# The input projection's causal convolution reads each product in its PSUM bank, without a padded copy in SBUF

**Profile.** How to read it: one execution, slowest core, us unless ns; L and a number is a source line. 1 busy time by engine, 2 the same in 40 slices (tenths; PEclk the granted TensorE clock), 3 DMA queues, 4 the chain that set the end, 5 groups by cost and what they waited for, 6 DMA issues and landing times. The chain is left out here.

```text
span 1576.3 us, 24386 instructions
## 1 busy us (share of the span) xinstructions
PE 1451.7 (92%) x9414; PEld 857.0 (54%) x9414; DVE 690.3 (44%) x1459; ACT 355.5 (23%) x744; POOL 249.9 (16%) x323
## 2 busy tenths in 40 slices
PE   8999888999799999797999979988999989979996
PEld 6788668887546445343454457874543433424442
DVE  3889838731523344233344258134333432323334
ACT  3766455220410111011111030123111111101111
POOL 5779606200100000000000000001000000000000
PEclk9999999899899999898999988998999999989999
DMA  7669362039299999999999965397999999999994
GB/s 277 214 187 242 120 180 82 2 112 397 98 375 423 423 422 424 421 424 423 419 423 423 412 258 201 110 400 280 419 425 420 424 422 424 423 423 423 424 421 182
DMA packets 105968, 512.44 MB, mean 325 GB/s; under 512 B 37220, under 2 KB 42404, under 8 KB 68732
## 3 DMA queue, kind: packets, MB, share of 16 engines
q1 hardware_dynamic: 96028, 481.81, 77.3%
q0 software_dynamic: 9824, 29.05, 4.9%
HBM read 508.92 MB, written 17.10 MB: 334 GB/s over the span
## 5 line engine op out<-in xcount | busy, mean ns | idle before, releaser
L2041 DVE TENSOR_TENSOR e_ac<-e_sl,banks 128x256 f32<-128x256 f32 x54 | 22.8, 421 | 410.5 <-ACT e_sl L1959 410.5
L1832 PE MATMUL banks<-upper,e_xgT 128*64 128x512 f32 (+1 forms) x880 | 197.2, 619 | 2.4 <-DMA upper<-in_moe_gate_up 2.2
L327 PE MATMUL banks<-hT,dense_ring 128*128 128x272 f32 x768 | 186.0, 401 | 5.1 <-DMA dense_ring<-in_w_in 5.1
L1420 POOL DMA_INDIRECT x_xg<-rows_dram,x_idx x54 | 53.8, 996 | 829.5 <-DVE x_idx L1412 823.4
L327 PEld LDWEIGHTS banks<-hT,dense_ring 128*128 128x128 f32 x768 | 148.2, 194 | 39.5 <-DMA dense_ring<-in_w_in 5.1
L1832 PE MATMUL banks<-dense_ring,e_xgT 128*64 128x512 f32 (+1 forms) x288 | 136.0, 628 | 35.7 <-issue 35.7
L1832 PE MATMUL banks<-experts,e_xgT 128*64 128x512 f32 (+1 forms) x720 | 160.9, 609 | 2.1 <-DMA experts<-in_moe_gate_up 1.2
L1959 ACT ACTIVATE e_sl<-banks 128x256 f32<-128x256 f32 x54 | 20.8, 385 | 498.4 <-PE banks L1832 498.4
L1832 PEld LDWEIGHTS banks<-upper,e_xgT 128*64 128x64 f32 (+1 forms) x880 | 65.5, 132 | 91.1 <-issue 91.1
L1852 PE MATMUL banks<-x_sg,route_consts 128*128 128x272 f32 x432 | 104.4, 393 | 0.5 <-DVE acc L2028 0.5
L1850 PE MATMUL banks<-route_consts,x_sg 128*128 128x512 f32 x216 | 97.6, 594 | 0.8 <-DVE acc L2025 0.8
(11 more groups left out here) (455 smaller groups left out, 2119.2 us busy)
## 6 DMA issues: line engine op xcount, KB each, us to landing
upper<-in_moe_gate_up SPq DMA_DIRECT2D x45, 2048.0 KB, 28.4
experts<-in_moe_gate_up SPq DMA_DIRECT2D x36, 2048.0 KB, 27.7
upper<-in_moe_down SPq DMA_DIRECT2D x43, 1024.0 KB, 26.7
experts<-in_moe_down SPq DMA_DIRECT2D x43, 1024.0 KB, 26.8
dense_ring<-in_moe_down SPq DMA_DIRECT2D x38, 1024.0 KB, 25.8
dense_ring<-in_moe_gate_up SPq DMA_DIRECT2D x18, 2048.0 KB, 20.8
dense_ring<-in_w_in SPq DMA_DIRECT2D x47, 512.0 KB, 4.9
upper<-in_moe_gate_up SPq DMA_DIRECT2D x20, 1024.0 KB, 16.4
```

The lines of the kernel that those rows point to most:

```text
L327: mm = pe.matmul(ps[g % 4][:, 0:T], slot[:, n % SLOTS_IN, c, :], hT[:, c, :], start=(c == 0), stop=(c == DC - 1))
L1420: pool.indirect_dma_start(out=ex["xg"][:, i % 2, :], out_offset=None, in_=mem["rows_dram"], in_offset=bass.IndirectOffsetOnAxis(ap=ex["idx ...
L1832: mm = pe.matmul(gub[e * n:(e + 1) * n, :], xgT[:, i % 2, c, e * n:(e + 1) * n], gate_up_weights(mem, j)[:, c, :], start=(c == 0), stop=(c ...
L2041: dve.tensor_tensor(ac[:], sl[:], gub[:, FF:], ALU.mult).then_inc(mul, 1)
```

**Old kernel.**

| what | value |
|---|---|
| time, median of 3 runs | 1575.53 us (1571.62 to 1586.13) |
| the profiled execution: its own time | 1578.2 us |
| the profiled execution: span | 1576.3 us |
| PE busy, whole span | 1451.7 us (92%) |
| DVE busy, whole span | 690.3 us (44%) |
| ACT busy, whole span | 355.5 us (23%) |
| POOL busy, whole span | 249.9 us (16%) |
| L382 ACT COPY, bank to `cin`, x32 | 12.3 us, 385 ns each |
| L497 DVE taps 1 and 2, x64 | 58.7 us, 916 ns each |
| L499 DVE tap 3, x32 | 27.7 us, 864 ns each |

**Task.**

```python
def _causal_dwconv(x, w):
    # y_t = sum_j w[j] x_{t-K+1+j}, K = 4, zeros before the first position
    k, c = w.shape
    return lax.conv_general_dilated(
        x, w[:, None, :].astype(x.dtype), window_strides=(1,), padding=[(k - 1, 0)],
        dimension_numbers=('NWC', 'WIO', 'NWC'), feature_group_count=c)

proj = jnp.einsum('bld,dc->blc', h, w_in)
gate_a, x_a, qkv, z, beta_logit, decay_logit = jnp.split(proj, AB_SPLITS, axis=-1)
xa = _causal_dwconv(x_a, conv_w) + conv_b.astype(x_a.dtype)
qkv = jax.nn.silu(_causal_dwconv(qkv, gdn_conv_w)).astype(f32).reshape(bsz, seq, 3, GDN_HEADS, GDN_HEAD_DIM)
q = _l2norm(qkv[:, :, 0])
k = _l2norm(qkv[:, :, 1])
```

**Modification.** The buffers `cin`, their zero columns and the copy into them are gone. ACT now reads the product in its bank and writes the newest tap (which needs no shift, so all 272 positions) into the result; DVE adds the three older taps from the same bank, each to the positions that it reaches (271, 270 and 269 of them). A bank with a convolved product is thus free when DVE has added its last tap, where it was free when ACT had copied it; a bank with any other product is free as before.

```diff
+    copied_at = sorted([place(n) for n in range(N) if n not in conv_at] + [4])
+    conv_places = [place(n) for n in conv_at]
...
-        cin = view(low, 2 * DC * STATES + STEP * 2 * S5_TILES, 4, T + CONV - 1)
...
             @block.tensor
             def _(pe):
+                def bank_free(g):
+
+                    if g - 4 in conv_places:
+                        pe.wait_ge(conv_done, conv_places.index(g - 4) + 1)
+                    else:
+                        pe.wait_ge(evacuated, copied_at.index(g - 4) + 1)
...
-                        pe.wait_ge(evacuated, 1)
+                        bank_free(4)
...
                     if g >= 4:
-                        pe.wait_ge(evacuated, g - 3)
+                        bank_free(g)
...
                         if n in conv_at:
-                            cs = conv_at.index(n)
-                            if cs >= 4:
-
-                                act.wait_ge(conv_done, cs - 3)
-                            act.copy(cin[:, cs % 4, CONV - 1:], src).then_inc(evacuated, 1)
-                            act.wait_ge(evacuated, place(n) + 1)
+                            tap = CONV - 1
                             if m < 24:
-                                act.activation(qkv[:, m, :], cin[:, cs % 4, 0:T], ACT.Identity,
-                                               scale=conv_w[:, m, 0:1]).then_inc(started, 1)
+                                act.activation(qkv[:, m, :], src, ACT.Identity,
+                                               scale=conv_w[:, m, tap:tap + 1]).then_inc(started, 1)
                             else:
-                                act.activation(xa[:, m - 32, :], cin[:, cs % 4, 0:T], ACT.Identity,
-                                               scale=conv_w[:, m - 8, 0:1], bias=conv_b[:, m - 32:m - 31]).then_inc(started, 1)
+                                act.activation(xa[:, m - 32, :], src, ACT.Identity,
+                                               scale=conv_w[:, m - 8, tap:tap + 1], bias=conv_b[:, m - 32:m - 31]).then_inc(started, 1)
...
             @block.vector
             def _(dve):
                 step = Chain(dve, conv_step)
-                dve.memset(cin[:, :, 0:CONV - 1], 0.0).then_inc(pads_zero, 1)
-                dve.wait_ge(pads_zero, 1)
...
-                    src, dst = cin[:, cs % 4, :], qkv[:, m, :] if m < 24 else xa[:, m - 32, :]
-                    w = lambda j: conv_w[:, m if m < 24 else m - 8, j:j + 1]
+                    src, dst = ps[place(n) % 4], qkv[:, m, :] if m < 24 else xa[:, m - 32, :]
+                    w = lambda j: conv_w[:, m if m < 24 else m - 8, CONV - 1 - j:CONV - j]
                     for j in (1, 2):
-                        step.done(dve.scalar_tensor_tensor(out=dst, in0=src[:, j:j + T], scalar=w(j), in1=dst,
+                        step.done(dve.scalar_tensor_tensor(out=dst[:, j:], in0=src[:, 0:T - j], scalar=w(j), in1=dst[:, j:],
                                                            op0=ALU.mult, op1=ALU.add))
-                    dve.scalar_tensor_tensor(out=dst, in0=src[:, 3:3 + T], scalar=w(3), in1=dst,
+                    dve.scalar_tensor_tensor(out=dst[:, 3:], in0=src[:, 0:T - 3], scalar=w(3), in1=dst[:, 3:],
                                              op0=ALU.mult, op1=ALU.add).then_inc(conv_done, 1)
```

More of the change, by code:

```diff
@@ L233, in in_projection @@
         started = sem("conv_started")
-        proj_done, evacuated, pads_zero = sem("proj_done"), sem("proj_evacuated"), sem("pads_zero")
+        proj_done, evacuated = sem("proj_done"), sem("proj_evacuated")
         conv_done, conv_step, silu_done = sem("conv_done"), sem("conv_step"), sem("silu_done")
@@ L366, in _ @@
                 s5_sines(act, sines, angles, smem)
-                act.wait_ge(pads_zero, 1)
                 act.wait_ge(loaded, 48)
@@ L493, in _ @@
                     dve.wait_ge(started, cs + 1)
-                    src, dst = cin[:, cs % 4, :], qkv[:, m, :] if m < 24 else xa[:, m - 32, :]
-                    w = lambda j: conv_w[:, m if m < 24 else m - 8, j:j + 1]
+                    src, dst = ps[place(n) % 4], qkv[:, m, :] if m < 24 else xa[:, m - 32, :]
+                    w = lambda j: conv_w[:, m if m < 24 else m - 8, CONV - 1 - j:CONV - j]
                     for j in (1, 2):
-                        step.done(dve.scalar_tensor_tensor(out=dst, in0=src[:, j:j + T], scalar=w(j), in1=dst,
+                        step.done(dve.scalar_tensor_tensor(out=dst[:, j:], in0=src[:, 0:T - j], scalar=w(j), in1=dst[:, j:],
                                                            op0=ALU.mult, op1=ALU.add))
-                    dve.scalar_tensor_tensor(out=dst, in0=src[:, 3:3 + T], scalar=w(3), in1=dst,
+                    dve.scalar_tensor_tensor(out=dst[:, 3:], in0=src[:, 0:T - 3], scalar=w(3), in1=dst[:, 3:],
                                              op0=ALU.mult, op1=ALU.add).then_inc(conv_done, 1)
                     if n == 4:
-                        dve.wait_ge(evacuated, 5)
+                        dve.wait_ge(evacuated, copied_at.index(4) + 1)
                         dve.tensor_scalar(s0, logit, hp[decay_rows, 1:2], None, ALU.add).then_inc(decay_in, 1)
```

**Effect.** New time over old: 0.9941, so faster.

The kernel after takes 1568.16 us (median of 20 runs, 1563.82 to 1576.27); the kernel before 1576.7 us (20 runs, the three of the table of before among them, 1568.12 to 1590.81). The medians lie 8.5 us apart. The ratio over all runs is 0.9941, 95% interval 0.9926 to 0.9956, or 9.3 us less (1576.7 x 0.0059; 6.9 to 11.7 us by the interval). The profiled execution spans 1565.5 us, where that of before spanned 1576.3 us.

What follows compares the result with a forecast made beforehand. PE was taken to bound the input projection. Idle time and slower matmuls, 4.12 + 2.29 + 0.55 = 6.96 us, made 7.4 us with the copy's 0.4 us, giving 1568 us, range 1560 to 1577 us.

Steps and rivals of the forecast that it cites:

- The copies: Input projection: of 32 copies of 0.39 us on ACT, only the last lies on the path; about 0.4 us gained.
- The reading of contention: Input projection: DVE and POOL contend for SBUF, an operand in PSUM avoids it; 96 taps fall to about 0.5 us.
- The sum: Input projection: 6.96 us from PE's wait and slower matmuls, with the copy 7.4 us gained.
- The wait, with the slow clock behind it: Last third of the input projection: PE's 4.12 us idle for DVE and slower matmuls behind it go; 6.96 us.
- the step that copies cost nothing before the last one: Input projection: PE's products follow almost without a gap, so ACT's work beside them costs nothing until the last one.
- The way to the other side: Input projection: POOL still stretches bank taps, PE waits 12 us in all where 7 are lost now; about 1584 us.
- the pace: Input projection, if bank taps stay stretched: DVE needs about 6 us per convolved product, PE about 4 us.
- That it reaches the end: End of the input projection: the stage ends in a barrier, so the kernel's end moves by as much, 7.4 us.

**Why the prediction was right.**

**The main cause.** In the kernel before, GpSimd's operations stretched VectorE's convolution taps, which read both operands from SBUF: they averaged 0.90 us. VectorE fell behind, and TensorE stood idle for it for 4.12 us (3.01 us in a second execution); the granted clock fell, to a mean of 0.66 (0.75) from 172 to 178 us, and the matmuls behind the wait were slower. Together this took 7.0 us (4.7 us) of the 9.1 us (7.2 us) by which the input projection, the first stage, became shorter. With one operand in a PSUM bank the 96 taps average 0.50 us, and the wait is gone. With ScalarE's 32 copies put back and only the taps left on the bank, the wait stayed away, the stage was 5.7 to 7.6 us shorter than before, and the whole kernel had a ratio of 0.9959 (0.9932 to 0.9986) where the full change has 0.9941 (0.9926 to 0.9956). With the kernel before kept as it was, but 24 of GpSimd's operations in the last third of the stage left out (layer 1's input weights are then zeros), taps of two SBUF operands took 0.50 us there and the wait was gone as well: the stage was 4.5 to 6.4 us shorter, at a ratio of 0.9941 (0.9909 to 0.9974). The copies have a share of their own, told below: without them, but with taps still stretched, a wait of about 2 us was left.

**The reading of contention was right.** It was taken from three rows: a tap of 1.38 us while GpSimd worked, one of 0.50 us when it had stopped, and a multiplication by a bank's row of 0.42 us between stretched taps. Many a stretched tap even has about the length of the GpSimd operation beside it: 1.38 us where those take 1.35 us, and 2.04 us beside one of 2.00 us, as the kernel before shows on VectorE and on GpSimd:

```profile
134.33 2.04 DVE L499 SCALAR_TENSOR_TENSOR upper<-route_consts,conv_w,upper 128x272 f32<-128x272 f32 x1
```

```profile
134.07 2.00 POOL L2474 TENSOR_TENSOR upper<-upper 128x992 f32<-128x992 f32 x1
```

The Trainium skill, page "SBUF — State Buffer", section "Who interferes with whom", has the rule: a VectorE instruction with two SBUF inputs contends with a GpSimd instruction that reads SBUF, and one with at most one SBUF input (outside the modes that use both ports) does not. The traces agree: the taps averaged 0.90 us with two SBUF inputs and 0.50 us with one.

**The sum was about right as a total, and its close fit is partly luck.** The time forecast was 1568 us, the measured one 1568.16 us; the gain forecast was 7.4 us, the measured one 9.3 us (6.9 to 11.7). The time fits to 0.2 us only because the kernel before also came out 1.2 us slower over 20 runs (1576.7) than over the three that the forecast started from (1575.53).

- The wait, with the slow clock behind it, was put at 6.96 us from one execution. It was 7.0 us there: at a spreading matmul (one that spreads a row into a bank of its own) before the wait the kernel after was 1.68 us ahead (157.96 against 156.28), at the next one behind it 8.71 us (182.22 against 173.51). But in the second execution of the kernel before it was nearer 4.7 us: 3.01 idle and 5.62 - 3.93 = 1.69 slow. A term read from one execution carries that spread.
- The copies were put at 0.4 us, on the ground that only the last lies on the path. With the taps on the bank in both kernels, putting the copies back lengthened the stage by 1.5 us (203.7 against 202.2). The last copy accounts for 0.47 us (TensorE's idle time before the next stage, 4.12 against 3.65 us). Another 0.91 us lay at about 51 us: TensorE waited for a square from ScalarE, which had fallen behind, for 1.40 us with the copies and 0.49 us without. Both are steady: 1.39 to 1.41 us and 4.12 to 4.14 us in the four executions with copies, 0.49 us and 3.65 to 3.68 us in the three without. So the step that copies cost nothing before the last one was wrong: they cost some 1.4 us beside the wait for VectorE. The wait at 51 us stood in the trace of before and was not counted:

```profile
51.67 0.73 PE L342 MATMUL banks<-qk_squares,ones 128*128 128x272 f32 x2 [1.41 <-ACT qk_squares L401]
```

The two terms as measured make 8.4 us in the first execution and 6.1 us in the second; the other 0.7 to 1.1 us of the stage's gain was not traced.

**Where the two parts overlap.** Their shares do not add. With the copies gone and the taps made to read SBUF (a buffer of zeros, so the convolution kept only its newest tap), the taps were stretched to 0.88 us and TensorE waited 1.96 us, or 2.14 us with the bank held to the last tap; the stage was then only 2.3 to 2.8 us longer than in the kernel after. So stretched taps cost 5.7 to 7.6 us beside the copies and 2.3 to 2.8 us without them; the other way round, the copies cost 4.4 to 6.8 us beside stretched taps and 1.5 us beside short ones. Both changes shorten the same wait, and whichever comes first takes most of it; by these traces taking out the copies alone brings more than half of the stage's gain, too. The wait itself exists only where the taps are stretched (four executions with, three without), and about 2 us of idle time without slow matmuls is what is left of it when only the copies go. Without the copies VectorE's first multiplication by a bank's row, for which TensorE waits, came 2.3 to 3.2 us earlier than before. TensorE was ahead by 0.9 to 1.6 us of that already at the spreading matmul at about 157 us, so the wait shortened by the rest, 0.9 to 2.2 us. What this rest comes from was not isolated; GpSimd's work also started at other moments in those executions.

**The way to the other side was priced wrongly.** It held that if taps from a bank were stretched, VectorE would need about 6 us for a convolved product where TensorE needs about 4, that the banks would be held some 2 us too long for each of about six products, and that the kernel would take about 1584 us. With taps stretched and the banks held to the last of them, TensorE never waited for a bank, and the stage took 205.0 us, where it took 204.5 us with the banks free as soon as ScalarE had read them, and 209.4 and 211.3 us in the kernel before. The step that fails is the pace: the last taps of six products followed one another in 29.2 us there (152.75 to 181.93), 4.9 us each, and TensorE made three products with their spreading in 12.7 us in the kernel after (156.94 to 169.65), 4.2 us each. VectorE thus falls behind by 0.6 us a product and not by 2. A bank is also wanted again only at the fourth product after, some 12 us later (an estimate from 3.93 us a product), and the wait for VectorE's multiplication slows TensorE as well; which of the two kept the banks free was not tested.

**That it reaches the end was right.** The first routed matmul on the first of the expert buffers started at 425.9 us, and at 436.8 and 432.9 us in the two executions of the kernel before, 7.0 to 10.9 us later; the whole kernel gained 9.3 us.

**What to carry to other kernels.**

Where GpSimd and VectorE work at the same time, look at the VectorE operations that read two SBUF tiles: if one line shows two durations (here 0.50 and 1.38 us for the same shape), read one operand where the product already lies, in PSUM, before looking for less work. Check first how long the banks can be held; here, with four banks and 3.9 us for a product, TensorE never waited for one, even with stretched taps. Ask what a copy on another engine delays before its end as well: here 32 of them cost 0.9 us at one wait that the forecast left out. Look for the row that waits for that engine in more than one execution, since a wait at the end of a backlog varies from run to run (3.0 and 4.1 us here).

**What the runs showed of the hardware that was not expected.**

The loss at the wait was partly clock, and it did not grow in step with the idle time. Granted clock of TensorE in stretches of 6 us (columns: stretch, its length, PE busy and matmuls, PEclk as a share of 2.4 GHz, DMA share, GB/s), kernel before:

```profile
166.00:172.00 6.00, 4.74 (x21) 1.00 0.53 182
172.00:178.00 6.00, 3.14 (x8) 0.66 0.46 169
178.00:184.00 6.00, 6.00 (x22) 0.77 0.01 3
184.00:190.00 6.00, 6.00 (x28) 1.00 0.22 87
```

Its second execution:

```profile
172.00:178.00 6.00, 3.83 (x11) 0.75 0.37 121
178.00:184.00 6.00, 6.00 (x27) 0.96 0.24 90
```

And the kernel with no copies and taps from SBUF:

```profile
166.00:172.00 6.00, 4.04 (x19) 1.00 0.61 196
172.00:178.00 6.00, 6.00 (x28) 1.00 0.18 70
```

After 4.12 us idle the sixteen matmuls of the next product took 6.22 us, after 3.01 us idle 5.62 us, after 1.96 us idle 3.93 us, the usual time at 2.4 GHz (granted clock 1.00). A mean of 0.66 or 0.75 is a stretch spent partly at the lower of the two levels (1.2 and 2.4 GHz). In these matmuls the first two waits thus cost 2.29 and 1.69 us on top of their own length, and the shorter one nothing.

A tap from a bank was as quick as an undisturbed tap from SBUF: 0.498 us on average for 269 to 271 elements against 0.50 us for 272.
